# Head pairs of the latent attention alternate between two pairs of PSUM banks

## The edit

`mla` head pairs 1 and 3 of a group write banks 6 and 7 instead of 4 and 5. Side work takes the pair that the current head pair does not use: slots 0, 1 (banks 6, 7) or 2, 3 (banks 5, 4); in the second last step of a group slots 2, 3, in the last one only slot 2. The first matmul of a head pair waits for the copies of whatever output last lay in its banks and for the evictions of the side work in them. In the closing step of a `mla` head pair (but those in a group's last two steps) no new chain of side matmuls begins, and a chain that has begun is finished in that step whatever the quota.

```diff
-    pj = Ring(nc, c["sems"], "pj", 3)
-    SIDE = (6, 7, 5)
+    pj = Ring(nc, c["sems"], "pj", 4)
+    SIDE = (6, 7, 5, 4)
...
+    def out_bank(i):
+
+        return 6 if U[i][0] == "mla" and U[i][2] % 2 else 4
...
         def take_bank(key, frees=1):
-            slot = min(range(3 if third else 2), key=lambda s: used[s])
+            slot = min(banks, key=lambda s: used[s])
...
             wait(e, pj.free[slot], need)
+            if SIDE[slot] in copied:
+                o, value = copied.pop(SIDE[slot])
+                e.wait_ge(s_of[o], value)
             return slot
...
             if opens:
-                wait(e, s_of[0], of0[i][0])
-                if kind != "sb":
-                    wait(e, s_of[1], of0[i][1])
-                if kind == "mem":
-                    wait(e, pj.free[2], pj.frees[2])
+                for o in range(1 if kind == "sb" else 2):
+                    bank = out_bank(i) + o
+                    if bank in copied:
+                        o2, value = copied.pop(bank)
+                        e.wait_ge(s_of[o2], value)
+                    wait(e, pj.free[SIDE.index(bank)], pj.frees[SIDE.index(bank)])
...
-                    m = e.matmul(ps[:, 4 + i2, c0:TG], vm[kb // 4][:, kb % 4, hp, i2:i2 + 2, :].rearrange("p a b -> p (a b)"), a[:, i2, c0:TG], start=opens,
+                    m = e.matmul(ps[:, out_bank(i) + i2, c0:TG], vm[kb // 4][:, kb % 4, hp, i2:i2 + 2, :].rearrange("p a b -> p (a b)"), a[:, i2, c0:TG], start=opens,
                                  stop=closes, skip_group_check=True)
             m.then_inc(s_av, 1)
+            if closes:
+                for o in range(1 if kind == "sb" else 2):
+                    copied[out_bank(i) + o] = (o, of1[i][o])
...
-            third = first[(n, "unit")] < i < after_sb[n] - 2
-            if i == first[(n, "unit")] + 1:
-                wait(e, s_of[1], of0[i][1])
+            if U[i][0] == "sb":
+                banks = (0, 1, 2) if i < after_sb[n] - 2 else (0, 1)
+            elif i + 2 >= after[n]:
+                banks = (2, 3) if i + 2 == after[n] else (2,)
+            else:
+                banks = (2, 3) if out_bank(i) == 6 else (0, 1)
...
             def ready(need):
                 nonlocal spent
+                if closes(i, "mla") and i + 2 < after[n] and need != ("mm", 0):
+                    return False
...
             work.run(ready)
+            if U[i][0] != "sb" and U[i][6] or i == after_sb[n] - 1:
+                work.run(lambda need: need == ("mm", 0))
...
-                e.tensor_copy(out=oa[:], in_=ps[:, 4, :]).then_inc(s_of[0], 1)
-                e.tensor_copy(out=ob[:], in_=ps[:, 5, :]).then_inc(s_of[1], 1)
+                e.tensor_copy(out=oa[:], in_=ps[:, out_bank(i), :]).then_inc(s_of[0], 1)
+                e.tensor_copy(out=ob[:], in_=ps[:, out_bank(i) + 1, :]).then_inc(s_of[1], 1)
```

More of the change, by code:

```diff
@@ L435, in tensor @@
         complete = 0
-        third = True
-        used = [0, 0, 0]
+        banks = (0, 1, 2)
+        used = [0] * len(SIDE)
+        copied = {}
         def finished(inst):
@@ L696, in values @@
                 for mt in range(2):
-                    e.matmul(ps[:, 4, :], memV[:, mt, hp * 128:(hp + 1) * 128], a[:, mt, :], start=mt == 0, stop=mt == 1)
+                    e.matmul(ps[:, out_bank(i), :], memV[:, mt, hp * 128:(hp + 1) * 128], a[:, mt, :], start=mt == 0, stop=mt == 1)
                 for mt in range(2):
-                    m = e.matmul(ps[:, 5, :], ones, a[:, mt, :], start=mt == 0, stop=mt == 1)
+                    m = e.matmul(ps[:, out_bank(i) + 1, :], ones, a[:, mt, :], start=mt == 0, stop=mt == 1)
             else:
                 for i2 in range(2):
-                    m = e.matmul(ps[:, 4 + i2, c0:TG], vm[kb // 4][:, kb % 4, hp, i2:i2 + 2, :].rearrange("p a b -> p (a b)"), a[:, i2, c0:TG], start=opens,
+                    m = e.matmul(ps[:, out_bank(i) + i2, c0:TG], vm[kb // 4][:, kb % 4, hp, i2:i2 + 2, :].rearrange("p a b -> p (a b)"), a[:, i2, c0:TG], start=opens,
                                  stop=closes, skip_group_check=True)
             m.then_inc(s_av, 1)
+            if closes:
+                for o in range(1 if kind == "sb" else 2):
+                    copied[out_bank(i) + o] = (o, of1[i][o])
         def sums(i):
@@ L857, in norm @@
                 wait(e, s_om, nm0[i])
-                e.activation(out=nrm[:], in_=ps[:, 5, :], func=AF.Ln).then_inc(s_of[1], 1)
+                e.activation(out=nrm[:], in_=ps[:, out_bank(i) + 1, :], func=AF.Ln).then_inc(s_of[1], 1)
                 e.wait_ge(s_of[1], of1[i][1])
@@ L1191, in output @@
                 wait(e, s_om, nm0[i])
-                e.tensor_copy(out=oc[:], in_=ps[:, 4, :]).then_inc(s_of[0], 1)
+                e.tensor_copy(out=oc[:], in_=ps[:, out_bank(i), :]).then_inc(s_of[0], 1)
             else:
@@ L1478, in bank_free @@
             e.wait_ge(s_a, NU - (NU - 1 - bank // 2) % 2)
-        elif bank < 6:
+        else:
             for o in range(2):
[L1481 to L1484, removed]
+                e.wait_ge(s_of[o], of1[NU - 1][o] - (bank < 6))
+            for slot in (2, 3) if bank < 6 else (0, 1):
+                e.wait_ge(pj.free[slot], pj.frees[slot])
     def weights_dead(e):
```

## What the kernel has to compute

```python
proj = h @ w_in                      # h = rms_norm(x); split into the three branches and the gates
# (A) multi-head latent attention, 8 heads, causal softmax
q_full, k_full = concat(q_nope, rope(q)), concat(k_nope, rope(k))
p = softmax(where(causal, q_full @ k_full.T * scale, min)); o_mla = p @ v_mla
# (B) stick-breaking attention, 8 heads
# (M) 4-head cross attention into 256 memory tokens
merged = sum(gate[i] * (o[i] @ w_branch_out[i]))
x = x + rms_norm(merged @ w_out)
x = x + rms_norm(square(relu(rms_norm(x) @ w_mlp_up)) @ w_mlp_down)
```

## The kernel as it stood

| | |
|---|---|
| time, median of 3 runs | 2961.92 us (2961.38 to 2963.26) |
| the profiled execution's own time | 2963.66 us |
| its span on the slowest core | 2962.0 us (cores 2952.0 to 2962.0) |
| granted clock of the cores | 0.994 to 0.996 |
| busy over the span | PE 2749.9 us (93%), ACT 1689.8 (57%), DVE 1308.0 (44%) |
| chain that ended last | PE 74%, ACT 11%, issue 8%, DVE 4%, DMA 2% |
| PE busy, 1100 to 1250 us | 136.83 of 150 us |
| ACT busy, 1100 to 1250 us | 137.66 of 150 us |

### Profiler output for the unedited kernel

One profiled execution on the slowest core, in us unless ns is written; L12 is line 12 of the kernel. 1 busy time (PEld: TensorE's weight loads), 2 busy tenths in 40 slices (PEclk: granted clock), 3 DMA queues, 4 the chain that ended last, 5 costly groups with the idle time before them and its releaser, 6 DMA issues.

```text
span 2962.0 us, 48778 instructions; the slowest of 8 cores (2952.0 to 2962.0 us)
## 1 busy us (share of the span) xinstructions
PE 2749.9 (93%) x15600; PEld 1372.0 (46%) x15600; DVE 1308.0 (44%) x2318; ACT 1689.8 (57%) x2575; POOL 484.7 (16%) x463
## 2 busy tenths in 40 slices
PE   4979898888898889899899999999999999999998
PEld 2433333322433333323344444444666666666665
DVE  5664544544456454543353333335433433433433
ACT  2378898999757899899953333333333333333332
POOL 1101010000010101011134444444200100100100
PEclk8999999999999999999999999999999999999999
DMA  8635375333273436134772222236421121221110
GB/s 175 117 82 101 72 122 87 64 62 64 65 134 71 103 65 96 36 69 72 151 151 94 93 93 93 93 114 207 144 56 37 51 58 37 52 57 37 51 43 29
DMA packets 148640, 251.54 MB, mean 85 GB/s; under 512 B 42736, under 2 KB 82800, under 8 KB 146352
## 3 DMA queue, kind: packets, MB, share of 16 engines
q0 software_dynamic: 56272, 103.01, 21.6%
q1 hardware_dynamic: 92128, 145.41, 16.1%
HBM read 266.56 MB, written 72.22 MB: 114 GB/s over the span
## 4 chain that ended last, share of the span: by engine, by line
PE 74%; ACT 11%; issue 8%; DVE 4%; DMA 2%; POOL 0%; DVEq 0%; SPq 0%; ACTq 0%; POOLq 0%
PE ps L1903 15%; PE ps L1934 15%; PE ps L1594 9%; PE ps L466 6%; PE ps L1598 5%; PE ps L1579 4%; PE ps L702 3%; PE ps L671 3%; ACT t_ef L891 3%; ACT t_aT L871 3%; ACT t_scr L883 2%; PE ps L719 2%; PE ps L715 2%; PE ps L661 2%; PE ps L693 2%
## 5 line engine op out<-in xcount | busy, mean ns | idle before, releaser
L1963 ACT ACTIVATE t_rl<-ps 128x256 bf16<-128x256 f32 x512 | 194.9, 384 | 579.2 <-PE ps L1903 550.4
L1903 PE MATMUL ps<-t_h2T,t_wup 128*128 128x256 bf16 x4096 | 522.8, 273 | 0.0
L1934 PE MATMUL ps<-t_wdn,t_uT 128*128 128x512 bf16 x2028 | 512.6, 379 | 0.0
L1903 PEld LDWEIGHTS ps<-t_h2T,t_wup 128*128 128x128 bf16 x4096 | 400.8, 98 | 145.1
L2033 DVE TENSOR_TENSOR t_uT<-t_rl 128x256 bf16<-128x256 bf16 x512 | 217.9, 433 | 554.2 <-ACT t_rl L1963 540.8
L466 PE MATMUL ps<-t_hT,t_wch 128*128 128x512 bf16 (+1 forms) x1376 | 345.4, 380 | 13.1 <-DMA t_wch<-w 6.3
L891 ACT ACTIVATE t_ef<-ps 128x1024 f32<-128x1024 f32 (+2 forms) x320 | 289.7, 905 | 92.6 <-PE ps L665 67.3
L1594 PE MATMUL ps<-t_hTc,t_wg 128*128 128x512 bf16 x1344 | 317.5, 379 | 0.0
L1638 ACT ACTIVATE t_gt<-ps,t_cols 128x512 f32<-128x512 f32 x168 | 115.3, 687 | 352.8 <-PE ps L1594 352.0
L871 ACT ACTIVATE t_aT<-ps 128x1024 bf16<-128x1024 f32 (+2 forms) x320 | 290.0, 906 | 25.1 <-PE ps L719 25.1
L883 ACT ACTIVATE t_scr<-t_ef 128x1024 bf16<-128x1024 f32 (+2 forms) x320 | 299.9, 937 | 0.0
(11 more groups left out here) (177 smaller groups left out, 3100.3 us busy)
## 6 DMA issues: line engine op xcount, KB each, us to landing
t_wch<-w POOLq DMA_DIRECT2D x132, 256.0 KB, 5.0
t_rx<-x SPq DMA_DIRECT2D x32, 512.0 KB, 8.3
out<-t_rx SPq DMA_DIRECT2D x32, 512.0 KB, 3.3
t_x<-out SPq DMA_DIRECT2D x16, 1024.0 KB, 5.8
out<-t_x SPq DMA_DIRECT2D x15, 1024.0 KB, 4.2
t_og<-oscr SPq DMA_DIRECT2D x8, 1536.0 KB, 12.0
hscr<-t_hT SPq DMA_DIRECT2D x8, 1024.0 KB, 3.9
wupscr<-wup POOLq DMA_DIRECT2D x16, 512.0 KB, 9.7
```

The source lines that it names most:

```text
L1903: m = e.matmul(ps[:, slot, 0:UT], wup[f // 4][:, k, (f % 4) * 128:(f % 4 + 1) * 128], h2T[n % 2][:, k, :], start=k == 0, stop=k == 7)
L1934: m = e.matmul(ps[:, 4 + z, :], uT[j % NU_T][:, tb * 128:(tb + 1) * 128], wdn[f // 4][:, f % 4, half * 512:(half + 1) * 512], start=f == 0 ...
```

## On the chip

The edit hardly moved the run time (+0.27%).

The changed kernel takes 2972.4 us (median), the kernel before 2963.26 us in the runs beside it; the ratio is 1.0027, with an interval of 1.0016 to 1.0038. The change makes the kernel slower by 0.3%, 8 to 9 us. The profiled execution has a span of 2970.9 us, PE busy 2764.4 us, and its cores show a granted clock of 0.990 to 0.994 where before it was 0.994 to 0.996. Some executions of every kernel here are far longer because the clock of half the chip drops; ratios and intervals leave them out, medians and ranges do not.

What follows compares the result with a forecast made beforehand. In the first phase's latent head pairs, PE and ACT run almost in step and the chain that ended last runs through PE. 2962 us less 12 for head changes plus 3 for side work gives 2953, range 2944 to 2963.

Steps and rivals of the forecast that it cites:

- PE waits 17.1 us for output copies at head changes, and the change takes these waits away: First phase, latent head pairs: PE's first values matmul of a new pair waits for DVE's output copies, 17.1 us over 19 waits.
- 24 changes at about 0.5 us give 12 us, as ACT is the next releaser: Three of four head-pair changes per group, 24 in all: about 0.5 of 0.68 us saved each before PE waits for ACT.
- The change of group and the memory heads keep their times: Last latent pair to first stick-breaking pair, and the memory heads: no change in time claimed.
- 3 us for the new rules of side work: Side work over eight groups: single bank in the last step, waits at bank swaps, no starts in closing steps; 3 us lost.
- The later phases keep their times: All phases after the first: no change in time claimed.
- The strongest way to slower, 2972 us, by evictions queued behind the copies at latent closings: Side evictions behind DVE's copies delay most of 24 changes, some 0.4 us each; slower by over 0.2% had chance 0.10.

## Review

### Why the prediction was wrong

The prediction was 2953 us, faster by 9 us; the time was 2972.4 us, slower by 8 to 9 us. The main cause is a scheduling rule that came with the new banks: side chains (rows of up to eight matmuls that fill one side bank) that have begun are run to their end at stage boundaries. One such chain in front of the last stick-breaking values delays the copy of their output and with it all memory heads. It accounts for most of the 12.2 us that the memory heads lost: with this chain alone no longer forced, they took 110.8 us, against 118.9 in the changed kernel and 106.8 before. With no forced chain in the memory heads or before them the kernel took 2963.88 us, the time before the change, banks and bank waits all kept. That kernel is no faster than the one before, because 10.7 us gained in the latent pairs stood against 3.4 us lost in the memory heads and 7.9 us in the stick-breaking units, the latter for the two reasons given below (the change of group and the half clock).

Times by stage are medians over the cores, from the start of one unit's last exponential to the start of the next unit's. The eight groups are counted 1 to 8.

- *PE waits 17.1 us for output copies at head changes, and the change takes these waits away.* Right. No wait of the latent values for those copies is left, and the latent units got 11.3 us shorter.
- *24 changes at about 0.5 us give 12 us, as ACT is the next releaser.* The sum was close, its parts were not. Only 12 of the 24 changes gained, those of the groups with 12 or 16 key blocks (3, 4, 7 and 8), at about 0.75 us each (9.0 us over four groups, more than the 0.5 forecast, since ACT then ran on without a break). The 12 changes in the shorter groups gave nothing. In those, ACT itself waits for DVE: the logarithm of the sums stands in ACT's program order ahead of the next exponentials, and it needs the copies and the small copies behind them. Core 0 in group 2 shows it. The logarithm (L862, L881) starts 2.27 us after DVE's first copy before the change and 2.28 us after it now, and PE then waits 1.44 us for ACT where it waited 0.70. The 0.68 us that it had waited for the copies a little earlier is gone, so nothing was gained. Before, then changed:

```profile
330.55 0.69 DVE L1196 COPY t_outs<-ps 128x512 f32<-128x512 f32 x1 [0.47 <-PE ps L702]
...
332.82 0.63 ACT L862 ACTIVATE t_nrm<-t_nrm 128x512 f32<-128x512 f32 x1 [0.31 <-DVE t_nrm L1206]
...
335.22 0.48 PE L671 MATMUL ps<-t_qh,t_kk 128*128 128x384 bf16 x2 [0.70 <-ACT t_aT L873]
```

```profile
332.15 0.69 DVE L1215 COPY t_outs<-ps 128x512 f32<-128x512 f32 x1 [0.93 <-PE ps L711]
...
333.91 0.42 DVE L1225 COPY t_nrm<-t_outs 64x512 f32<-64x512 f32 x1
...
334.43 0.63 ACT L881 ACTIVATE t_nrm<-t_nrm 128x512 f32<-128x512 f32 x1 [0.32 <-DVE t_nrm L1225]
...
335.69 2.62 ACT L892 ACTIVATE t_aT<-ps 128x1024 bf16<-128x1024 f32 x3
...
336.83 0.49 PE L679 MATMUL ps<-t_qh,t_kk 128*128 128x384 bf16 x2 [1.44 <-ACT t_aT L892]
```

 In the longer groups DVE works out a reciprocal for all but the last pair and ACT has no such wait. The other 3.0 us of the latent sum, in group 5, are side work that went over to its memory heads, not a gain: with the forced chains alone put into the kernel before and no bank moved, that group's latent units were about 4 us shorter and its memory heads 4.2 us longer.
- *The change of group and the memory heads keep their times.* This is the step that failed. The memory heads lost 12.2 us and the stick-breaking units 7.1 us. The forecast, and the description of the change, read the forced chain only as a matter of the inner latent closings, while its condition also holds in each memory step, in the last stick-breaking step and in the closing step of a group's last latent pair. At the group change, the first two stick-breaking units lost 0.7 to 0.8 us in three groups. That took two things together: a wait of 0.86 us for the only side bank, and then a chain of eight matmuls, 1.89 us, run to its end before the new scores. With the chain no longer forced there, or with the last pair back in banks 4 and 5 so that the wait was gone, the loss was gone.
- *3 us for the new rules of side work.* Too small by far: about 16 us. That is 6.9 us in the memory heads outside group 5, a net 2.2 us in group 5 (5.2 lost, 3.0 returned), and 7.1 us in the stick-breaking units. Of these 7.1, about 3 are the group change (the first two units of seven groups, on cores without a half-clock stretch there); about 3 more, an estimate from cores with and without such a stretch, are half clock. The 16 us less the 9.0 us gained are the 7.7 us by which the attention phase grew, to within 1 us.
- *The later phases keep their times.* Right: 1468.4 us behind the attention phase, 1469.9 before.
- *The strongest way to slower, 2972 us, by evictions queued behind the copies at latent closings.* It had the time by luck, not by its cause: on the slowest core, waits of the latent values for side evictions are 1.8 us in all, over four waits, and the latent units got shorter.

The half clock is a contributor. In the attention phase each core had 6 to 11 stretches, most of them 3.4 us long, in which PE's granted clock was 0.5 (1.2 GHz), against 1 or 2 before. Each cost 0.5 to 1.2 us in the stick-breaking units, about 1 us in group 4's latent units, and nothing in group 2's memory heads. By the Trainium skill, "TensorE: Matmul & The Clock Gate", section Terms, the penalty is the time at the reduced rate times one minus the rate, so an estimate of 1.7 us for 3.4 us at half rate. The traces have less, and why is not shown. The half clock isn't the main cause, since with the forced chains out of the memory heads the stretches stayed at 5 to 9 per core and the time still came back. Nor do those forced chains bring it: put alone into the kernel before, they left it at 1 to 3 stretches.

What stays open: how much faster than the kernel before the alternation is with forced chains only at the three inner closings of a group. Its attention phase was 3.1 us shorter by the median of cores, but the ratio of times was 1.0001 with an interval of 0.9971 to 1.0030. Seven executions stand behind that ratio. In three, two neighbouring cores had a mean granted clock of 0.983 to 0.985, and they took 2973.6 to 2977.4 us; the other four, with every core at 0.991 or more, took 2957.2 to 2958.8 us, and all fourteen of the kernel before with such clocks took more (2961.4 to 2966.6). That speaks for some 5 us, but leaving executions out was decided after they were seen. Also open is which rule of the change brings the half-clock stretches, and what sets off each single one.

### What to carry to other kernels

A rule that keeps shared buffers safe, such as finishing what has begun, is a cost of its own: list every step in which its condition holds, and ask what is issued behind it in program order and who waits for that. Look first at filler work ahead of the instruction that releases the next stage. Here 0.86 us more of it made that stage 1.1 us longer, and with that much left out the loss was gone. Another hand-over of the same kernel had room: 1.0 us more delay cost nothing there, 1.9 us more cost 0.7 to 0.8. And before a removed wait is counted at every place where it occurs, see whether another engine waits for the same data in each of them.

### What the runs showed of the hardware

- The same step costs the same to 0.1 us on all cores: the memory heads of group 3 were 1.1 us longer on all eight. Summed by stage, a change of 0.3% can be taken apart.
- PE fell to half clock without a long stop, after 1.75 us of idleness within 3.2 us. It came back 3.4 us later, and the price was 0.5 to 1.2 us in the stick-breaking units and nothing in one group's memory heads.
- Two neighbouring cores can run at a granted clock of 0.81 while another stays at 1.00: in one trace cores 0 and 1 did from about 29 to 190 us, but for short stretches at 0.5.
